# Thirteen chunks of each input projection from split rows and weights, with six convolution taps on ScalarE and GpSimd

**Trace summary.** How to read it: one execution, slowest core, us unless ns; L and a number is a source line. 1 busy time by engine, 2 the same in 40 slices (tenths; PEclk the granted TensorE clock), 3 DMA queues, 4 the chain that set the end, 5 groups by cost and what they waited for, 6 DMA issues and landing times.

```text
span 1072.0 us, 16669 instructions
## 1 busy us (share of the span) xinstructions
PE 1050.1 (98%) x6027; PEld 917.1 (86%) x6027; DVE 883.1 (82%) x1293; ACT 698.1 (65%) x902; POOL 89.4 (8%) x92
## 2 busy tenths in 40 slices
PE   9999999999999999999999999999999999999997
PEld 8898999999998897788887888878788888888786
DVE  5988866566777998559998899988898999999776
ACT  3437544344454247458887888878788888888665
POOL 1440000000000350001010010100000001003000
PEclk9999999999999999989999999999999999999999
DMA  8623555554434442439999999999999999999911
GB/s 338 233 79 122 206 210 208 183 192 185 164 150 158 173 158 80 158 139 395 369 358 386 356 400 375 370 382 369 374 368 369 395 369 367 393 378 403 379 75 41
DMA packets 23895, 289.69 MB, mean 270 GB/s; under 512 B 3176, under 2 KB 3208, under 8 KB 7072
## 3 DMA queue, kind: packets, MB, share of 16 engines
q1 hardware_dynamic: 21184, 280.32, 68.4%
q0 software_dynamic: 2656, 8.63, 2.7%
HBM read 283.07 MB, written 5.87 MB: 270 GB/s over the span
## 4 chain that ended last, share of the span: by engine, by line
PE 81%; DVE 6%; DMA 5%; ACT 3%; issue 3%; POOL 1%; DVEq 0%; ACTq 0%; SPq 0%; POOLq 0%
PE bank L714 13%; PE bank L718 13%; PE bank L717 12%; PE bank L765 9%; PE bank L789 9%; PE bank L792 9%; PE bank L793 9%; DMA ring<-wstream 5%; DVE wlo L1399 2%; PE bank L805 2%; ACT whi L965 1%; PE bank L613 1%; PE bank L648 1%; DVE bank L1582 1%; POOL wlo L490 0%
## 5 line engine op out<-in xcount | busy, mean ns | idle before, releaser
L1399 DVE TENSOR_TENSOR wlo<-ring,whi 128x1024 fp32r<-128x1024 f32 x382 | 458.6, 1220 | 51.0 <-ACT whi L965 39.3
L965 ACT ACTIVATE whi<-ring 128x1024 fp32r<-128x1024 f32 x384 | 403.3, 1059 | 92.3 <-PE bank L714 67.6
L714 PE MATMUL bank<-whi,gh_hi 128*128 128x512 f32 x512 | 205.5, 401 | 1.7 <-DVE wlo L1399 1.7
L718 PE MATMUL bank<-whi,gh_lo 128*128 128x512 f32 x512 | 200.0, 391 | 0.0
L717 PE MATMUL bank<-wlo,gh_hi 128*128 128x512 f32 x512 | 199.6, 390 | 0.0
L789 PE MATMUL bank<-gh_hi,whi 128*128 128x264 f32 x624 | 181.2, 290 | 3.7 <-POOL wlo L490 1.9
L792 PE MATMUL bank<-gh_lo,whi 128*128 128x264 f32 x624 | 177.1, 284 | 0.0
L793 PE MATMUL bank<-gh_hi,wlo 128*128 128x264 f32 x624 | 177.0, 284 | 0.0
L1061 ACT ACTIVATE whi<-ring 128x1024 fp32r<-128x1024 f32 x107 | 112.0, 1048 | 29.4 <-PE bank L789 29.3
L789 PEld LDWEIGHTS bank<-gh_hi,whi 128*128 128x128 f32 x624 | 117.8, 189 | 5.1 <-issue 2.7
L714 PEld LDWEIGHTS bank<-whi,gh_hi 128*128 128x128 f32 x512 | 96.1, 188 | 26.5 <-DVE wlo L1399 8.0
(11 more groups left out here) (290 smaller groups left out, 1344.2 us busy)
## 6 DMA issues: line engine op xcount, KB each, us to landing
ring<-wstream SPq DMA_DIRECT2D x130, 2048.0 KB, 8.5
y_rows<-work POOLq DMA_DIRECT2D x7, 384.0 KB, 7.4
ring<-wstream SPq DMA_DIRECT2D x1, 1536.0 KB, 10.2
h<-x_in SPq DMA_DIRECT2D x2, 528.0 KB, 4.0
par<-par_in SPq DMA_DIRECT2D x2, 494.5 KB, 6.9
y_out<-work SPq DMA_DIRECT2D x2, 396.0 KB, 2.4
c_sample<-xc POOLq DMA_DIRECT2D x2, 372.0 KB, 3.6
stc<-state_in SPq DMA_DIRECT2D x2, 360.0 KB, 9.5
```

What stands on the lines that cost most here:

```text
L714: mm = pe.matmul(out[:, :], xh, whi[:, pos, cols_], start=(k == 0), stop=False)
L718: mm = pe.matmul(out[:, :], xl, whi[:, pos, cols_], start=False, stop=(k == last))
L965: nc.scalar.activation(halves(whi[:, q % SPLITS, :]), unit_quarter(q), ACT.Copy).then_inc(S["hi"], 1)
L1399: v.tensor_tensor(halves(wlo[:, q % SPLITS, :]), unit_quarter(q), halves(whi[:, q % SPLITS, :].bitcast(F32)), ALU.subtract).then_inc(S["lo ...
```

**Timings so far.**

| what | value |
|---|---|
| time, median of 3 runs | 1071.7 us (1071.28 to 1073.33) |
| time of the profiled execution | 1073.58 us |
| its span in the trace | 1072.0 us |
| busy: TensorE, VectorE, ScalarE, GpSimd | 1050.1, 883.1, 698.1, 89.4 us |
| granted TensorE clock, mean | 0.993 of full speed |
| TensorE waiting in 0 to 110 us, longest waits | start 1.6 us; ScalarE's squares 0.9 and 0.7; low parts by GpSimd 0.3; convolution of C by VectorE 0.3 |
| TensorE waiting in 325 to 430 us | low parts by GpSimd 1.6 us; ScalarE's squares 0.9 and 0.7; gained rows 0.6; convolution of C by VectorE 0.3 |

**Computes.**

```python
n = rmsnorm(h, g_mix)
z = n @ w_in                                   # 1024 -> 19 chunks of 128 channels
conv_a, new_a = causal_dwconv(gate_c * xa, prev_a, w_conv_a)     # A: 3 taps, 3 chunks
y_a = gate_b * conv_a
zb = gelu(z[..., o3:o4])                                         # B: 4 chunks
u = zb[..., :D_B];  v = layernorm(zb[..., D_B:], g_ln_b, b_ln_b)
y_b = u * chunk_mix(v, w_s, b_s)
glu = zc[..., :D_C] * sigmoid(zc[..., D_C:])                     # C: 6 chunks
conv_c, new_c = causal_dwconv(glu, prev_c, w_conv_c)             # 31 taps, 3 chunks of 128 channels
y_c = silu(layernorm(conv_c + b_conv_c, g_ln_c, b_ln_c))
h = h + concat(rmsnorm(y_a), rmsnorm(y_b), rmsnorm(y_c)) @ w_o
```

**Modification.**

- `N_NORMED` goes from 9 to 13: all of `zab`, B's four chunks too, is computed in the split way from normalised rows. Their weight quarters get a high part by ScalarE and a low part by GpSimd.
- B's four banks are emptied by ScalarE's GELU directly; before, VectorE multiplied them by the reciprocal root into a tile that ScalarE then read.
- Of the 31 taps of C's first chunk, the last six are made by ScalarE (product) and GpSimd (copy, then adds) ahead of the low parts; VectorE adds the sum once at the end.
- The taps of the sample columns are run by VectorE ahead of the prompt's 26 next taps; before, they stood behind the last tap.
- The copies of the convolution states go from VectorE to GpSimd. GpSimd's two stores of C's states stand behind the low parts.
- One copy of a gate's rows by ScalarE (`gate_rows`) stands ahead of the wait for `scaled`.

```diff
-N_NORMED = 3 * CA
+N_NORMED = N_ZAB
...
+TAPS_AT_CHUNK = (4, 2, 0)
+TAPS_AHEAD_OF = {}
+POOL_TAPS = sum(TAPS_AT_CHUNK) + sum(TAPS_AHEAD_OF.values())
+VECTOR_TAPS = (TAPS_C - POOL_TAPS, TAPS_C, TAPS_C)
 POOL_LOW = [range(splits(NEED[c] - 1), splits(NEED[c] - 1 + N_NORMED)) for c in NORMED_FROM]
...
+        def tap_product(n):
+            return ycat[:, 4 + n % 4, 0:SEQ]
...
-                pool.wait_ge(S["glu"], 2 * CC)
-                pool.dma_start(c_prompt[l], cpad[:, :, SEQ:SEQ + TAPS_C - 1]).then_inc(stored, 16)
-                pool.dma_start(c_sample[l], xc[:, :, :, :]).then_inc(stored, 16)
-
-                for i in POOL_LOW[l]:
+                pool.wait_ge(loaded, 48 * (l + 1))
+                nc.gpsimd.tensor_copy(xa[:, :, :, 0:TAPS_A - 1], sta[:, :, :, :]).then_inc(states_copied, 1)
+                nc.gpsimd.tensor_copy(xc[:, :, :, 0:TAPS_C - 1], stc[:, :, :, :]).then_inc(states_copied, 1)
+
+                taps_made = [0]
+
+                def some_taps(n):
+
+                    for _ in range(n):
+                        n = POOL_TAPS * l + taps_made[0]
+                        pool.wait_ge(tap_products, n + 1)
+                        if taps_made[0]:
+                            pool.wait_ge(pool_step, n)
+                            i = nc.gpsimd.tensor_tensor(cv[:, 0, 0:SEQ], cv[:, 0, 0:SEQ], tap_product(n), ALU.add)
+                        else:
+                            i = nc.gpsimd.tensor_copy(cv[:, 0, 0:SEQ], tap_product(n))
+                        i.then_inc(pool_step, 1)
+                        taps_made[0] += 1
+
+                some_taps(sum(TAPS_AT_CHUNK))
+                for n, i in enumerate(POOL_LOW[l]):
+                    some_taps(TAPS_AHEAD_OF.get(n, 0))
                     pool.wait_ge(dense["hi"], i + 1)
...
+                assert taps_made[0] == POOL_TAPS
+
+                pool.wait_ge(S["glu"], 2 * CC)
+                pool.dma_start(c_prompt[l], cpad[:, :, SEQ:SEQ + TAPS_C - 1]).then_inc(stored, 16)
+                pool.dma_start(c_sample[l], xc[:, :, :, :]).then_inc(stored, 16)
...
-                project_fp32(B["zab"], 2 * CB, gz)
-
-                average(bank[5], D_B, [zb[:, c, :] for c in range(CB)], S["mean"], (S["gelu"], 1))
                 pe.wait_ge(split_rows["lo"], 2 * l + 2)
+                project(B["zab"], 2 * CB, *normed)
+
+                average(bank[5], D_B, [zb[:, c, :] for c in range(CB)], S["mean"], (acc_evac, B["zab"] + 1))
                 project(B["zab"] + 2 * CB, 2, *normed)
...
+            def tap_products_upto(l, n):
+                for n in range(products[0], POOL_TAPS * l + n):
+                    if n >= 4:
+                        act.wait_ge(pool_step, n - 3)
+                    k = TAPS_C - POOL_TAPS + n % POOL_TAPS
+                    nc.scalar.activation(tap_product(n), cpad[:, 0, k:k + SEQ], ACT.Copy,
+                                         scale=col(l, "w_conv_c", k)).then_inc(tap_products, 1)
+                    products[0] += 1
...
+                    for l, low in enumerate(POOL_LOW if S is dense else ()):
+                        if i in low:
+                            tap_products_upto(l, sum(TAPS_AT_CHUNK) + sum(
+                                v for m, v in TAPS_AHEAD_OF.items() if m <= i - low[0]))
...
+                    if c:
+                        tap_products_upto(l, sum(TAPS_AT_CHUNK[:c + 1]))
...
+                        act.wait_ge(S["glu"], 1)
+                        tap_products_upto(l, TAPS_AT_CHUNK[0])
                         continue
                     if c == 1:
                         act.wait_ge(S["glu"], 2)
                 for c in range(CB):
                     high_upto(dense_quarters(B["zab"] + c))
-                    act.wait_ge(acc_evac, B["zab"] + c + 1)
-                    nc.scalar.activation(zb[:, c, :], ycat[:, c, :], ACT.Gelu_apprx_tanh).then_inc(S["gelu"], 1)
+                    act.wait_ge(acc_ready, B["zab"] + c + 1)
+                    act.wait_ge(acc_evac, B["zab"] + c)
+                    nc.scalar.activation(zb[:, c, :], bank[(B["zab"] + c) % BANKS][:, 0:T],
+                                         ACT.Gelu_apprx_tanh).then_inc(acc_evac, 1)
...
+                gate_rows(B["zab"] + 2 * CB + 2)
                 act.wait_ge(S["scaled"], 1)
                 for c in range(CB):
                     nc.scalar.activation(lnb[:, c, :], lnb[:, c, :], ACT.Identity, bias=col(l, "b_ln_b", c),
                                          scale=col(l, "g_ln_b", c)).then_inc(S["ln_b"], 1)
                 for c in range(2 * CB + 2, N_ZAB):
-                    if c < N_ZAB - CA and c % 2 == 0:
+                    if c == 2 * CB + 4:
...
-                def states():
-
-                    dve.wait_ge(loaded[l], 48)
-                    if l:
-                        dve.wait_ge(tails, l)
-                    nc.vector.tensor_copy(xa[:, :, :, 0:TAPS_A - 1], sta[:, :, :, :])
-                    link(nc.vector.tensor_copy(xc[:, :, :, 0:TAPS_C - 1], stc[:, :, :, :]))
...
-                        open_chunks = [c for c in range(chunks) if taps_done[c] < TAPS_C]
+                        open_chunks = [c for c in range(chunks) if taps_done[c] < VECTOR_TAPS[c]]
...
-                        dst = cv[:, c, 0:SEQ] if k == TAPS_C - 1 else acc
+                        dst = cv[:, c, 0:SEQ] if c and k == TAPS_C - 1 else acc
...
+                    dve.wait_ge(states_copied, 2 * (l + 1))
...
-                    dve.wait_ge(dve_step, max(last))
-                    nc.vector.tensor_tensor(cv[:, :, SEQ:T], cv[:, :, SEQ:T], cols(l, "b_conv_c").unsqueeze(
-                        2).to_broadcast([P, CC, NB]), ALU.add).then_inc(S["taps"], 1)
-
-                for c in range(2 * CB):
-                    evacuate(B["zab"] + c, ycat[:, c, :])
-                    some_taps(4)
-                    low_upto(dense_quarters(B["zab"] + c))
-                    some_taps(3)
+                    link(nc.vector.tensor_tensor(cv[:, :, SEQ:T], cv[:, :, SEQ:T], cols(l, "b_conv_c").unsqueeze(
+                        2).to_broadcast([P, CC, NB]), ALU.add))
+
+                sample_taps()
+
+                some_taps(26)
                 dve.wait_ge(S["mean"], 1)
-                dve.wait_ge(S["gelu"], CB)
+                dve.wait_ge(acc_evac, B["zab"] + CB)
...
                 some_taps(TAPS_C * CC)
-                sample_taps()
+                dve.wait_ge(pool_step, POOL_TAPS * (l + 1))
+                dve.wait_ge(dve_step, max(last))
+                nc.vector.tensor_tensor(cv[:, 0, 0:SEQ], cv[:, 0, 0:SEQ], bank[6][:, 0:SEQ], ALU.add).then_inc(S["taps"], 1)
                 mix_a(0)
```

More of the change, by code:

```diff
@@ L290, in build @@
         ones_ready = sem("ones_ready")
-        loaded = [sem(f"layer_inputs_loaded_{l}") for l in range(DEPTH)]
+        loaded = sem("layer_inputs_loaded")
+        states_copied, tap_products, pool_step = (sem(n) for n in ("states_copied", "tap_products", "pool_step"))
         par_loaded = sem("parameters_loaded")
@@ L315, in build @@
         L = [{n: sem(f"{n}_{l}") for n in (
-            "gh_mix", "sq_mix", "ms", "root", "sigmoid_zc", "glu", "gelu", "taps",
+            "gh_mix", "sq_mix", "ms", "root", "sigmoid_zc", "glu", "taps",
             "mean", "centred", "squared", "variance", "root_v", "scaled", "ln_b", "vt", "vtok", "mixed",
@@ L359, in layer_inputs @@
                 sp.dma_start(sta[:, :, :, :], state_in[l, :, 0:NST_A].rearrange(
-                    "p (c b k) -> p c b k", c=CA, b=NB)).then_inc(loaded[l], 16)
+                    "p (c b k) -> p c b k", c=CA, b=NB)).then_inc(loaded, 16)
                 sp.dma_start(stc[:, :, :, :], state_in[l, :, NST_A:NST_A + NST_C].rearrange(
-                    "p (c b k) -> p c b k", c=CC, b=NB)).then_inc(loaded[l], 16)
-                sp.dma_start(pe_in[:, :, :], p_in[l]).then_inc(loaded[l], 16)
+                    "p (c b k) -> p c b k", c=CC, b=NB)).then_inc(loaded, 16)
+                sp.dma_start(pe_in[:, :, :], p_in[l]).then_inc(loaded, 16)
             def load(slot, pos, landed=landed):
@@ L869, in _ @@
                 project(B["zab"] + N_ZAB - 1, 1, *normed)
-                pe.wait_ge(loaded[l], 48)
+                pe.wait_ge(loaded, 48 * (l + 1))
                 def embed(k, n):
@@ L1046, in _ @@
             done_hi = [0]
+            products = [0]
+            def tap_products_upto(l, n):
[6 more added lines that the diff above has]
+                    products[0] += 1
             def high_upto(n, S=dense):
                 for i in range(done_hi[0], n):
+                    for l, low in enumerate(POOL_LOW if S is dense else ()):
+                        if i in low:
+                            tap_products_upto(l, sum(TAPS_AT_CHUNK) + sum(
+                                v for m, v in TAPS_AHEAD_OF.items() if m <= i - low[0]))
                     q = SPLIT_Q[i] if S is dense else (PRE_MOE + N_EXP * UNIT_SLOTS) * QUARTERS + i
@@ L1587, in _ @@
                     if c == 0:
```

(5 more changed lines are left out.)

**Effect.** Change in run time: +1.3%.

The changed kernel took 1086.05 us (median of 4, 1082.01 to 1088.43) against 1071.49 us in the same measurement: 1.0134 times the time before, 95% interval 1.0108 to 1.016. It is slower by about 14 us.

A forecast was written before the change was run, and what follows sets the result against it. TensorE was taken to bound each layer's head, with VectorE as full beside it. Chunks -5.3 us, shorter waits -1.4 and new waits +2 gave -4.7 us, to 1067.0 us, range 1063.0 to 1071.5.

The forecast's parts named there:

- a split chunk is cheaper than a float32 chunk: TensorE, mixer B's four chunks in each of two layers: 2.82 instead of 3.48 us a chunk, 5.3 us saved in all.
- the chunks lie on the path: Head of each layer: the 5.3 us saved on TensorE's chunks was counted in full towards the kernel's time.
- GpSimd keeps up: GpSimd's low parts cost 2.6 us a quarter, just under a chunk; its six adds finish while the zc chunks run.
- strongest way to end slower: GpSimd falls behind with 13 quarters and adds, ScalarE held by tap waits; TensorE waits some 4 us a layer: 1074.5 us.
- come hardly earlier: Mixer B's centred rows, from VectorE at 48.6 us before, stay near that, since 26 taps and the sample taps precede them.
- new wait of about 1 us: TensorE, each layer: wants the squares of B's centred rows at about 49 instead of 52 us; +2 us in the sum.
- the convolution would be ready 3 to 4 us earlier: VectorE loses evacuations, six taps and state copies, sample taps come first; convolution ready 3 to 4 us earlier, TensorE asks 2.6 earlier.
- the wait for the taps (0.3 us) would go: TensorE's wait for the convolution in each layer disappears: 0.3 us a layer.
- part of the 0.7 us for the squares behind it: TensorE's wait for squares behind the convolution wait shrinks: 0.4 us a layer of 0.7 us.
- the rest of the change helps VectorE: VectorE is relieved of four evacuations, six taps and the state copies; the sample taps (2.1 us) come before the others.

**Why the prediction was wrong.**

The prediction was 1067.0 us, 4.7 us faster than 1071.7 us; the kernel took 1086.05 us and became about 14 us slower.

The main cause: with mixer B's four chunks split, GpSimd makes low weight parts from 25.7 us on, while VectorE still runs instructions with two SBUF operands. Those take longer beside GpSimd's. Three sample products took 4.31 instead of 1.06 us, and all such instructions of layer 0 together lost 7.2 us ahead of B's centring, which came at 55.29 instead of 48.59 us. TensorE stood 7.2 us in each layer, its clock fell to half speed in that wait, and up to the end of the second head 11.1 us were lost. With the low parts of the first seven weight quarters cut to 32 of 1024 columns on GpSimd and all else as changed, the products took 1.07 us, the wait was 0.8 us in layer 0 and 1.9 us in layer 1, and the kernel 1069.75 us against 1072.76 of the kernel before.

- That a split chunk is cheaper than a float32 chunk, 2.82 against 3.48 us by counts of records, was right and a little too large. The starts of the matmuls give 2.98 and 3.56 us, so four chunks save 2.3 us a layer and not 2.6. TensorE did ask for the squares of B's centred rows 2.3 us earlier.
- That the chunks lie on the path was right for TensorE, but only as long as VectorE keeps pace.
- That GpSimd keeps up was right in the main: TensorE waited for its low parts for 1.0 us in layer 1 and not in layer 0. The strongest way to end slower that the prediction named had GpSimd itself as the late engine, at 1074.5 us; the wait came about through VectorE.
- The step that failed is that mixer B's centred rows "come hardly earlier", with a new wait of about 1 us. The place of the new wait was right and its size was not: 7.2 us, with the rows 6.7 us later than before. With GpSimd's low parts shortened the wait was 0.8 and 1.9 us, near the predicted size, so what the prediction lacked is what GpSimd takes from VectorE. All of VectorE's durations were taken from the kernel before, where GpSimd had its first low part at 38.17 us, behind the GLU products, and the sample taps ran at 69 us, when it was at the end of them. Moved to 38 us, they met the low parts that the change had moved there. The prediction priced GpSimd's work as GpSimd's time only, and not as time taken from VectorE. The trace of the kernel before had the price in one place: an instruction with two SBUF operands took 0.43 us with GpSimd idle and 1.29 us under its low parts.
- That the convolution would be ready 3 to 4 us earlier failed by the same step: it was ready 3.4 us later in layer 0 (74.9 instead of 71.5 us), and 3.0 us earlier with GpSimd's low parts shortened.
- A wait of 7.2 us also has a second price that was not in the sum: TensorE came out of it at 1.2 GHz. The matmuls right behind the wait took 1.8 us longer than before in layer 0 and 2.8 us longer in layer 1.
- That the wait for the taps (0.3 us) would go, and part of the 0.7 us for the squares behind it, was right: the second became 0.3 us. But TensorE came to them late itself. With the sample taps put back behind the prompt's taps the first wait was 1.1 us a layer, and the time was that of the kernel before (1073.17 us, ratio 1.0006).
- That the rest of the change helps VectorE was right: with B's chunks back in float32 and everything else of it kept, the kernel took 1068.32 us, ratio 0.9974 with an interval of 0.9955 to 0.9992.

What stays open: behind the heads the changed kernel's profiled execution took 607.0 us from the first expert's matmul on, before 602.2 us, and three other kernels with 13 split chunks 606.1 to 607.7 us. These 4 to 5 us may be why even the kernel with shortened low parts gained only 0.2%; that was not shown. They lie in part behind 1000 us: TensorE has a wait of 2.1 us there that no signal explains, and its mean granted clock in 1000 to 1060 us was 0.94, before 0.97, and 1.00 with B's chunks back in float32 (601.1 us for the same stretch). Ahead of the experts it was the other way round: in 420 to 480 us the clock was 0.94 before and 1.00 in the changed kernel, which gained 3.0 us there. These are single executions, and whether the clock's falls there belong to the kernel or to the execution stays open. Adding 128 or 256 empty instructions to TensorE's program in the kernel before did not bring the loss about.

**What to carry to other kernels.**

When work moves to GpSimd, lay its timeline beside VectorE's and look at which VectorE instructions stand under it: those with both tensor operands in SBUF grew here by 1.1 us each beside subtractions of 1.25 us, so that a product of eight columns cost 1.2 us, while those with an operand in PSUM cost what they did. A duration read from a stretch where the other engine was idle is not the duration after the move. And when TensorE gets faster, check the one engine that feeds the next synchronisation; a wait of several microseconds can cost the clock besides (here 1.8 and 2.8 us behind waits of 7.2 us).

**What the runs showed of the hardware.**

- The same product of eight columns took 0.17 us in GpSimd's gap and 1.23 us beside its subtractions; two-operand instructions of 248 or 256 columns grew by about 1.1 us each as well. Among these the price went by the number of instructions, not by their size. Beside GpSimd's shorter adds (1.0 us each) two instructions of 1056 columns grew by 0.7 us together.
- A tap with one operand in PSUM took the same time whatever GpSimd did: six taps took 3.10 us at 20.8 us beside GpSimd's adds and 3.10 us at 21.5 us in the kernel before, where GpSimd was idle; six later ones took 2.44 us beside its low parts and 2.44 us without them.
- TensorE's granted clock fell to 0.50 within 7.2 us without a matmul, and it came back to 1.00 while TensorE was busy again, in layer 0 some 4 us and in layer 1 some 6 us after it resumed. At 0.50 split matmuls started 0.22 us apart, at 1.00 0.12 us.
- The kernel before scattered from 1067.35 to 1075.79 us over 56 executions on several chips. With ten executions of one kernel and thirteen to twenty of the other the interval of a ratio was still about 0.2% to either side.
